# A decoder layer on eight cores: x loaded in rows of tokens, turned and scaled at once by TensorE, and the modulation moved to ScalarE

## The chip, the cores and the metric

The kernel runs on the 8 cores of one Trainium2 chip, each with its own program. The metric is device time in microseconds of the slowest core. Each core has five engines: PE (TensorE; its weight loads are PEld), DVE (VectorE), ACT (ScalarE), POOL (GpSimd) and SP, which here only issues DMA. They run their own instructions in order and meet at semaphores.

## What is computed

One layer of a decoder, in float32: a modulated RMS norm, a hybrid mixer (sparse attention beside a state-space mixer), an MLP. Only its first lines matter here:

```python
def _normalize(x):
    xf = x.astype(jnp.float32)
    return xf * lax.rsqrt(jnp.mean(xf * xf, axis=-1, keepdims=True) + EPS)
...
    c_act = jax.nn.silu(c)
    for layer in range(DEPTH):
        mod = (c_act @ ada_w[layer] + ada_b[layer])[:, None, :]
        sh_m, sc_m, gt_m, sh_f, sc_f, gt_f = jnp.split(mod, N_MOD, axis=-1)
        h = rms_norm(x, norm_g[layer, 0]) * (1 + sc_m) + sh_m
        y = hybrid_mixer(h, w_in[layer], kv_norm_g[layer], ...)
```

x has 1024 tokens of 1024 features. So h = x / norm(token) * gain(feature) + shift(feature), and everything after it is products of h with weights.

## The kernel before

Every core owns 128 query tokens (core c those from 128 c on) and computes h for all tokens up to its own, at the end of a frame of 1024 tokens whose front is zero. A product is done in three passes of float32r: each operand is split into a rounded part (`_hi`) and what is left (`_lo`), and hi·hi, hi·lo and lo·hi are added in PSUM. h is kept feature by feature: `h_hi` and `h_lo` have 128 features on the partitions, 8 slices k of features, and 1024 tokens along the free dimension. P is 128, KT and NT are 8.

What the start of the program does, in the code before:

- SP loads c, x (`x_t`, transposed by the host, 8 slices of 512 KB), `vec`, `consts` (the identity and three masks, 256 KB), then the modulation weights `ada0` (8 slices of 1 MB; slice k makes shift and scale of the features of slice k), `small_raw` after the first of them, and `rows`. All stand in one queue.
- The norms: ScalarE squares each slice of x (L1022), TensorE sums over features with a column of ones, the sums are copied, turned into columns, rooted, and spread over all partitions by 8 products with the identity (`rms`).
- VectorE multiplies `ada0[k]` with silu(c) and sums along the row (`ada_dot`, L1289, two per slice: shift and scale); `make_gain` (L1295) makes the gain of slice k and counts `mod_ready`.
- For each slice k, VectorE computes x_t = x · gain · rms (L1316), ScalarE adds the shift and rounds (L1063, `h_hi`), VectorE takes the rest (L1320, `h_lo`), and POOL multiplies the last three tokens of every tile but the last with `valid` (L648, 21 elements of `h_hi` and of `h_lo`: "the masks"). VectorE's dots for the next slice stand between its operations.
- `small` on TensorE: as soon as slice k is masked (`h_split`), 24 matmuls multiply it with the 360 columns of `small_hi` and `small_lo` (the latent of keys and values, the index key, dt); one bank of PSUM for each of the 8 tiles of tokens.
- ScalarE squares the results of a tile as it is done; VectorE adds eps (L1336, 128x4), waits for the root and reads the banks of tiles 0 and 1. Then they are free for the first conv product.

From there a list, ORDER, fixes what each engine does in which order: steps U 0 and U 1 (conv products of unit n, with the weights `xw_hi`, `xw_lo`; L682 is the line of all matmuls), QI (index queries, from the first four weight units in `ring`), KQ, and so on. ScalarE rounds the conv weights (`xw_high`, L1042), POOL makes their lower part (`xw_low`, L612), and `h_own` (L654) behind the first two of them. In the kernel before, the first two `xw_high` stand between slices 4, 5 and 6 on ScalarE. SP's queue loads xw 0 and 1 when the first gain is there, the first four ring units when `small_lo` is made, and the rest by ORDER.

Of the kernel before, what the change touches and what calls it, by code (L numbers as in the profile page):

```python
# [12 lines left out]
P = 128  # L13
# [216 lines left out]

ADA_UNITS = 4 * KT
# [17 lines left out]
def build_program(nc):  # L249
# [6 lines left out]
    d_xt = dram("xt", KT, P, SEQ)  # L256
# [31 lines left out]
    h_lo = place("h_lo", [P, KT, SEQ], F32R)  # L288
    mask2 = place("mask2", [P, SEQ], F32, H_AT)
# [58 lines left out]
    x_t = place("x_t", [P, KT, SEQ])  # L348
# [29 lines left out]
    x_sq = [place(f"x_sq{i}", [P, SEQ], F32, CK_AT + 4 * K * i) for i in range(2)]  # L378
    SCORE_AT = at[0]
    score = place("score", [P, SEQ])  # L380
    rms = place("rms", [P, SEQ], F32, CK_AT + 8 * K)
# [24 lines left out]
    top8 = place("top8", [P, 8])  # L406
    att_stat = place("att_stat", [P, 2, 4])
# [3 lines left out]
    one_col, one_row = unit_tile[:, 0:1], unit_tile[0:1, :]  # L411
# [15 lines left out]
    with ctx:  # L427
        ps = ctx.enter_context(nc.psum_tensor("ps", [P, 8, 512], F32))

        def sem(name):  # L430
# [7 lines left out]
        xt_in = [sem(f"xt_in{k}") for k in range(KT)]  # L438
# [54 lines left out]

        def conv_tap(u, s):
# [13 lines left out]
        def _(sp):  # L508
# [22 lines left out]
            for k in range(KT):  # L531
                sp.dma_start(x_t[:, k, :], d_xt[k]).then_inc(xt_in[k], 16)
            sp.dma_start(vec[:, :], d_vec).then_inc(vec_in, 16)
            sp.dma_start(consts[:, :], d_consts).then_inc(consts_in, 16)
            for k in range(KT):
                sp.dma_start(ada0[k].rearrange("p a b -> p (a b)"), d_ada0[k]).then_inc(ada0_in[k], 16)
                if k == 0:
                    sp.dma_start(small_raw[:, :, :], d_small).then_inc(small_in, 16)
            sp.dma_start(rows[:, :], d_rows).then_inc(rows_in, 16)
# [7 lines left out]
            sp.wait_ge(xn_ready, KT)  # L547
# [58 lines left out]
        def _(pool):  # L606
# [8 lines left out]
            def ada_unit(i):  # L615
# [26 lines left out]
            pool.wait_ge(vec_in, 16)  # L642
            valid = vec[:, V_VALID:V_VALID + NT - 1].rearrange("p (t o) -> p t o", o=1).broadcast_to([P, NT - 1, TAPS - 1])
            for k in range(KT):
                pool.wait_ge(h_low_by_dve, k + 1)
                for part in (h_hi, h_lo):
                    ends = part[:, k, 0:OWN0].rearrange("p (t s) -> p t s", s=P)[:, :, P - TAPS + 1:P]
                    nc.gpsimd.tensor_tensor(ends, ends.bitcast(F32), valid, ALU.mult).then_inc(h_low if part is h_hi else h_split, 1)  # L648
                pool.wait_ge(h_low, k + 1)
# [3 lines left out]
            pool.wait_ge(h_split, KT)  # L653
# [26 lines left out]
        def _(pe):  # L680
# [54 lines left out]
            pe.wait_ge(rstd_ready, 1)
# [981 lines left out]
```

## Time and profile before

| | us |
|---|---|
| median of 3 runs | 691.48 (690.83 to 751.0) |
| the profiled execution, whole | 693.1 |
| its span (slowest core, number 5) | 691.3 |
| spans of the other cores | 684.1 to 691.2 |
| busy: PE / DVE / ACT / POOL | 640.2 / 517.5 / 374.9 / 154.6 |

How to read it: a row of a timeline gives start and duration in us from the span's start, engine, line, operation, and out<-in with the shape. Behind it, in brackets, stands how long the engine had been idle and what ended that. The chain of waits is followed back from the last instruction: at each step to what released it. Matmuls overlap, so a matmul's duration is longer than the distance to the next one.

### The profile page before, as it was taken

Reading aid. Unit: us, or ns where it says so; the run is one execution under the profiler, and the core shown is the slowest. Engines: PE = TensorE matmul, PEld = TensorE weight load, DVE = VectorE, ACT = ScalarE, POOL = GpSimd, SP = SyncE. Lnnn points to the kernel's source line nnn. Section 1 sums busy time; section 2 is a strip of 40 time slices with the busy share of each in tenths; the row PEclk is TensorE's granted clock in tenths of the full one; section 3 lists DMA queues with packets and bytes.
Section 4 is the critical chain, followed back from the end, with each engine's and each line's share of the span. In section 5 each row is a group of like instructions: output and inputs, shape, how many; then the busy total and the mean of one; then the engine's idle time right before and its main releaser. Section 6 shows DMA issues by size and latency. Waiting matters only on the chain.

```text
span 691.3 us, 8228 instructions; the slowest of 8 cores (684.1 to 691.3 us)
## 1 busy us (share of the span) xinstructions
PE 640.2 (93%) x3082; PEld 514.0 (74%) x3082; DVE 517.5 (75%) x642; ACT 374.9 (54%) x448; POOL 154.6 (22%) x84
## 2 busy tenths in 40 slices
PE   7658799999989999999999988998999998899996
PEld 1357777888766878788877877786788885688885
DVE  0399657759768695887759698688886569899996
ACT  5523453554462444724341477587565565688884
POOL 0122511146754458427511000000010000000000
PEclk9869999999999999999999999999999999999999
DMA  8994302122454145423350289487364499599991
GB/s 225 339 325 141 92 16 106 31 92 91 133 175 149 32 152 155 124 87 103 114 210 1 64 267 319 176 301 243 122 204 169 128 327 341 181 299 341 335 340 75
DMA packets 32449, 123.19 MB, mean 178 GB/s; under 512 B 3605, under 2 KB 3861, under 8 KB 31002
## 3 DMA queue, kind: packets, MB, share of 16 engines
q1 hardware_dynamic: 32410, 122.67, 53.7%
q8 instruction: 25, 0.41, 0.3%
q14 instruction: 14, 0.11, 0.1%
HBM read 122.13 MB, written 0.52 MB: 177 GB/s over the span
## 4 chain that ended last, share of the span: by engine, by line
PE 68%; DVE 16%; ACT 4%; DMA 4%; issue 3%; POOL 2%; SPq 1%; DVEq 0%; ACTq 0%; POOLq 0%
PE ps L682 65%; DMA ada<-ada 3%; DVE ada L1289 3%; DVE conv L1383 1%; DVE h_lo L1320 1%; DVE x_t L1316 1%; PE ps L844 1%; POOL ada_sum L623 1%; DVE part_lo L592 1%; PE ps L927 1%; ACT part_hi L1058 1%; DMA ada_in_t<-ada_rest 1%; DVE score L1359 1%; DVE conv L1385 1%; DVE top L1357 1%
## 5 line engine op out<-in xcount | busy, mean ns | idle before, releaser
L1058 ACT CAST part_hi<-ring 128x1024 fp32r<-128x1024 f32 x136 | 140.9, 1052 | 33.3 <-PE ps L682 31.1
L682 PE MATMUL ps<-h_hi,xw_hi 128*128 128x512 f32 (+1 forms) x352 | 137.6, 391 | 3.2 <-DVE dt L1347 2.9
L682 PE MATMUL ps<-h_lo,xw_hi 128*128 128x512 f32 (+1 forms) x352 | 134.9, 383 | 0.0
L682 PE MATMUL ps<-h_hi,xw_lo 128*128 128x512 f32 (+1 forms) x352 | 108.8, 383 | 0.0
L1383 DVE SCALAR_TENSOR_TENSOR conv<-ps,vec_sb,conv 128x1023 f32<-128x1023 f32 (+2 forms) x48 | 54.0, 1125 | 53.2 <-ACT conv L1120 52.3
L592 DVE TENSOR_TENSOR part_lo<-ring,part_hi 128x1024 fp32r<-128x1024 f32 x68 | 81.4, 1220 | 13.1 <-ACT part_hi L1058 11.6
L592 DVE TENSOR_TENSOR low_extra<-ring,part_hi 128x1024 fp32r<-128x1024 f32 x68 | 80.9, 1218 | 7.6 <-ACT part_hi L1058 6.6
L612 POOL TENSOR_TENSOR xw_lo<-xw_raw,xw_hi 128x1024 fp32r<-128x1024 f32 x24 | 57.3, 2387 | 107.5 <-ACT xw_hi L1042 107.5
L682 PEld LDWEIGHTS ps<-h_hi,xw_hi 128*128 128x128 f32 x352 | 67.2, 191 | 15.6 <-issue 3.1
L623 POOL TENSOR_TENSOR ada_sum<-ada_sum,ada_in_t 128x1024 f32<-128x1024 f32 x28 | 67.0, 2392 | 47.1 <-ACT ada_in_t L1048 45.2
L682 PEld LDWEIGHTS ps<-h_hi,xw_lo 128*128 128x128 f32 x352 | 67.1, 191 | 13.1
L682 PEld LDWEIGHTS ps<-h_lo,xw_hi 128*128 128x128 f32 x352 | 67.3, 191 | 11.9
L1120 ACT ACTIVATE conv<-ps,vec_sb 128x1024 f32<-128x1024 f32 (+1 forms) x24 | 23.7, 988 | 77.1 <-PE ps L682 77.0
L1096 ACT ACTIVATE conv<-conv,vec_sb 128x1024 f32<-128x1024 f32 x16 | 18.4, 1153 | 43.5 <-DVE conv L1385 43.5
L1289 DVE CUSTOM_DVE_ANT_0 ada<-ada,c_row_sb,vec_sb 128x1024 f32<-128x1024 f32 x16 | 21.6, 1353 | 26.1 <-DMA ada<-ada 26.1
L1357 DVE MAX8 top<-score 128x8 f32<-128x1024 f32 x32 | 39.2, 1225 | 0.8
L1359 DVE MATCH_REPLACE8 score<-top,score 128x1024 f32<-128x1024 f32 x32 | 38.7, 1209 | 0.0
L682 PE MATMUL ps<-small_hi,h_hi 128*128 128x360 f32 x64 | 22.7, 355 | 15.1 <-POOL h_lo L648 14.8
L682 PE MATMUL ps<-part_hi,own_hi 128*128 128x512 f32 x80 | 32.5, 407 | 2.3 <-DVE low_extra L592 2.3
L1048 ACT ACTIVATE ada_in_t<-ada_in_t,c_act 128x1024 f32<-128x1024 f32 x28 | 30.8, 1138 | 6.0 <-DMA ada_in_t<-ada_rest 6.0
L682 PE MATMUL ps<-part_hi,own_lo 128*128 128x512 f32 x80 | 31.7, 396 | 0.0
L675 POOL TENSOR_TENSOR y_t_lo<-y_tm,y_t_hi 128x512 fp32r<-128x512 f32 x4 | 5.4, 1356 | 114.0 <-ACT y_t_hi L1187 114.0
(290 smaller groups left out, 1319.5 us busy)
## 6 DMA issues: line engine op xcount, KB each, us to landing
ring<-w_units SPq DMA_DIRECT2D x140, 512.0 KB, 7.5
ada_in_t<-ada_rest SPq DMA_DIRECT2D x32, 512.0 KB, 3.9
xw_raw<-w_conv SPq DMA_DIRECT2D x24, 512.0 KB, 4.7
ada<-ada SPq DMA_DIRECT2D x8, 1024.0 KB, 28.6
x_t<-xt SPq DMA_DIRECT2D x8, 512.0 KB, 10.7
small_raw<-w_small SPq DMA_DIRECT2D x1, 1440.0 KB, 20.8
w_uk_sb<-w_uk_t SPq DMA_DIRECT2D x1, 1024.0 KB, 10.7
w_uv_sb<-w_uv_r SPq DMA_DIRECT2D x1, 1024.0 KB, 7.4
```

The source lines that it names most:

```text
L592: engine.tensor_tensor(part_lo[s][:, :, :], ring_of(n)[:, :, :], part_hi[s][:, :, :].bitcast(F32), ALU.subtract).then_inc(unit_low[low_sid ...
L612: nc.gpsimd.tensor_tensor(xw_lo[s][:, :, :], xw_raw[s][:, :, :], xw_hi[s][:, :, :].bitcast(F32), ALU.subtract).then_inc(xw_split, 1)
L623: nc.gpsimd.tensor_tensor(ada_sum[b][:, :], ada_sum[b][:, :], ada_in_t[i % 2][:, :], ALU.add).then_inc(ada_added, 1)
L682: return nc.tensor.matmul(o, a, b, start=start, stop=stop)
L1048: nc.scalar.activation(t if k else ada_sum[b][:, :], t, ACT.Copy, scale=c_act[:, k:k + 1]).then_inc(ada_scaled, 1)
L1058: nc.scalar.copy(part_hi[n % PARTS][:, :, :], ring_of(n)[:, :, :]).then_inc(unit_rounded, 1)
L1096: nc.scalar.activation(dst, src, ACT.Silu, bias=bias).then_inc(silu_done, 1)
L1120: nc.scalar.activation(o, src, ACT.Copy, scale=vec[:, V_CW + TAPS * i + TAPS - 1:V_CW + TAPS * (i + 1)]).then_inc(tap_done, 1)
L1289: V.add(ve.tensor_tensor_reduce(out=ada0[k][:, part, :], in0=ada0[k][:, part, :], in1=c_row[:, :], scale=1.0, scalar=ada_bias[:, c], op0=A ...
L1357: ve.max(top8[:, :], score[:, :]).then_inc(topk_step, 1)
L1359: ve.match_replace(score[:, :], top8[:, :], score[:, :], TAKEN).then_inc(topk_step, 1)
L1383: V.link(ve.scalar_tensor_tensor(o, src, w, o, ALU.mult, ALU.add))
```

## The change

- x is loaded in rows of tokens (`x_tm`, 8 tiles of 128 tokens and 1024 features). Each tile's square sum is one ScalarE operation with an accumulator, its root a second one. VectorE takes the reciprocal and multiplies it into the identity: a diagonal of the tile's norms (`turn_diag`).
- TensorE multiplies every 128x128 block of x with that diagonal. The product is the block turned to features on partitions and scaled by the norms. There are 64 such blocks: slices 0 to 3 tile by tile, as x comes in, then slices 4 to 7 one after the other, each when its pair of PSUM banks is free again.
- ScalarE copies slices 1, 2, 5, 6, 7 out of PSUM and VectorE slices 3 and 4; slice 0 is read from PSUM. ScalarE then does the whole modulation, h_full = xn · gain + shift (L1038), and rounds it (L1041). VectorE only takes the rest (L1348), without `x_t`.
- The masks go from POOL to VectorE (L1351). The half of `small_lo` that POOL made goes to VectorE too, in quarters (L1341), and `small_raw` is loaded in two halves.
- `xw_high` of units 0 and 1 follows slice 7 on ScalarE. `rows` goes behind xw 0 and 1 on SP's queue, and the identity is loaded ahead of x, the other three blocks of `consts` behind the first slice of `ada0`.
- The small product of slice 0 takes the tiles in the order in which their banks are read.

```diff
@@ sync @@
             sp.dma_start(c_in[:, :], d_c_row).then_inc(c_row_in, 16)
-            for k in range(KT):
-                sp.dma_start(x_t[:, k, :], d_xt[k]).then_inc(xt_in[k], 16)
+            sp.dma_start(ident, d_consts[:, 0:P]).then_inc(consts_in, 16)
+            for t in range(NT):
+                sp.dma_start(x_tm[:, t, :], d_x[t]).then_inc(x_in[t], 16)
             sp.dma_start(vec[:, :], d_vec).then_inc(vec_in, 16)
-            sp.dma_start(consts[:, :], d_consts).then_inc(consts_in, 16)
...
-            sp.dma_start(rows[:, :], d_rows).then_inc(rows_in, 16)
             sp.wait_ge(mod_ready, 1)
             load_xw(0)
             load_xw(1)
-            sp.wait_ge(small_split, 1)
-            sp.wait_ge(small_split_by_dve, 1)
+            sp.dma_start(rows[:, :], d_rows).then_inc(rows_in, 16)
+            sp.wait_ge(small_split_by_dve, 4)
             for n in range(FIRST_SPLIT):
                 load_unit(n)
@@ tensor @@
+            def turn_scaled(k, t):
+
+                b = 2 * XN_BANK[k] + t // 4
+                return mm(ps[:, b, t % 4 * P:t % 4 * P + P], x_tm[:, t, k * P:(k + 1) * P], turn_diag[:, t, :], start=True, stop=True)
...
             for t in range(NT):
-                ins = mm(ps[:, t // 4, (t % 4) * P:(t % 4 + 1) * P], stat[:, S_VR + t:S_VR + t + 1].broadcast_to([P, P]), ident,
-                         start=True, stop=True)
-            ins.then_inc(rms_done, 1)
+                pe.wait_ge(diag_made, t + 1)
+                for k in range(4):
+                    ins = turn_scaled(k, t)
+            ins.then_inc(xn_turned, 1)
+            for k in range(4, KT):
+                pe.wait_ge(*((xn_by_act, 1), (xn_by_act, 2), (xn_by_dve, 1), (h_made, 1))[k - 4])
+                for t in range(NT):
+                    ins = turn_scaled(k, t)
+                ins.then_inc(xn_turned, 1)
...
             for k in range(KT):
-                pe.wait_ge(h_split, k + 1)
-                pe.wait_ge(small_split if k < KT // 2 else small_split_by_dve, 1)
-                for t in range(NT):
+                pe.wait_ge(h_split, 2 * k + 2)
+                pe.wait_ge(small_split_by_dve, k // 2 + 1)
+                for t in range(NT) if k else FIRST_TILES:
...
@@ scalar @@
+            for t in range(NT):
+                act.wait_ge(x_in[t], 16)
+                v = stat[:, S_V + t:S_V + t + 1]
+                A.link(nc.scalar.activation(x_sq[:, :], x_tm[:, t, :], ACT.Square, accum_out=v))
+                nc.scalar.activation(v, v, ACT.Sqrt, scale=1.0 / D, bias=eps_col[:, :]).then_inc(root_ready, 1)
...
+            def h_slice(k):
+
+                act.wait_ge(mod_ready, k + 1)
...
+                nc.scalar.activation(tiles_of(dst) if k >= 4 else dst, src, ACT.Identity, scale=gain[:, k:k + 1],
+                                     bias=mod0[:, 2 * k:2 * k + 1]).then_inc(h_made, 1)
+                act.wait_ge(h_made, k + 1)
+                nc.scalar.copy(h_hi[:, k, :], dst).then_inc(h_rounded, 1)
+
+            xn_copy(1)
+            xn_copy(2)
+            h_slice(0)
...
+            small_high(0)
+            for k in (5, 6, 7):
+                xn_copy(k)
+            for k in range(1, KT):
+                h_slice(k)
+                if k < 4:
+                    small_high(k)
+            xw_high(0)
+            xw_high(1)
@@ vector @@
+            for t in range(NT):
+                dve.wait_ge(root_ready, t + 1)
+                r = stat[:, S_VR + t:S_VR + t + 1]
+                V.link(ve.reciprocal(r, stat[:, S_V + t:S_V + t + 1]))
+                ve.tensor_scalar(turn_diag[:, t, :], ident, r, None, ALU.mult).then_inc(diag_made, 1)
...
+            ve.tensor_copy(xn(3), two(2 * XN_BANK[3])).then_inc(xn_by_dve, 1)
+            dve.wait_ge(xn_turned, 2)
+            ve.tensor_copy(xn(4), tiles_of(two(2 * XN_BANK[4]))).then_inc(xn_by_dve, 1)
...
+            def h_low(k):
+
                 dve.wait_ge(h_rounded, k + 1)
...
+                V.link(ve.tensor_tensor(h_lo[:, k, :], h_full[:, k, :], h_hi[:, k, :].bitcast(F32), ALU.subtract))
+                for part in (h_hi, h_lo):
+                    ends = part[:, k, 0:OWN0].rearrange("p (t s) -> p t s", s=P)[:, :, P - TAPS + 1:P]
+                    ve.tensor_tensor(ends, ends.bitcast(F32), valid, ALU.mult).then_inc(h_split, 1)
+
+            h_low(0)
+            small_low(0)
+            for k in range(1, KT):
+                ada_dot(k, 0)
+                ada_dot(k, 1)
+                make_gain(k)
+                if k > 1:
+                    h_low(k - 1)
+                if k in (2, 4, 6):
+                    small_low(k // 2)
+            h_low(KT - 1)
```

Where the order of instructions moves, at three places. On VectorE, one round of the loop over slices, before (a dot of `ada` is one ISA row, the row behind it reads its accumulator):

```order
L1316 SCALAR_TENSOR_TENSOR x_t<-x_t,gain,rms 128x1024 [waits mod_ready]
L1289 ISA ada_2_99,mod_188<-ada_2_99,c_row_sb,vec_sb 128x1024 [waits ada0_in2]
L1289 ISA mod_188 128x1
L1320 SCALAR_TENSOR_TENSOR h_lo<-x_t,mod_188,h_hi 128x1024 [waits h_rounded]
L1289 ISA ada_2_99,mod_188<-ada_2_99,c_row_sb,vec_sb 128x1024
L1289 ISA mod_188 128x1
L1295 SCALAR_TENSOR_TENSOR gain<-mod_188,vec_sb 128x1 [waits dve_own]
```

The same round in the change, at the dots of slice 3:

```order
L1310 ISA ada_3_101,mod_189<-ada_3_101,c_row_sb,vec_sb 128x1024 [waits ada0_in3]
L1310 ISA mod_189 128x1
L1310 ISA ada_3_101,mod_189<-ada_3_101,c_row_sb,vec_sb 128x1024
L1310 ISA mod_189 128x1
L1316 SCALAR_TENSOR_TENSOR gain<-mod_189,vec_sb 128x1 [waits dve_own]
L1348 TENSOR_TENSOR h_lo<-h_full,h_hi 128x1024 [waits h_rounded,mod_ready]
L1351 TENSOR_TENSOR h_hi<-h_hi,vec_sb 128x7x3 [waits dve_own]
L1351 TENSOR_TENSOR h_lo<-h_lo,vec_sb 128x7x3
```

The `x_t` operation is gone, two masks have come, and the low part taken in a round is that of the slice before. On ScalarE, in the change, from the two first copies of turned slices on:

```order
L1029 COPY h_full<-ps 128x1024 [waits xn_turned] x2
L1038 ACTIVATE h_full<-ps,mod_189,gain 128x1024 [waits mod_ready]
L1041 CAST h_hi<-h_full 128x1024 [waits h_made]
L1050 CAST small_hi<-small_raw 128x720 [waits small_in]
L1029 COPY x_tm<-ps 128x8x128 [waits xn_turned] x3
L1038 ACTIVATE h_full<-h_full,mod_189,gain 128x1024 [waits xn_by_act,mod_ready]
L1041 CAST h_hi<-h_full 128x1024 [waits h_made]
```

Slice 1 is modulated (the second L1038) only behind the three copies of slices 5 to 7. On POOL, before, the first rows behind its start (the pair of masks stands 8 times, then the conv weights):

```order
L626 TENSOR_TENSOR small_lo<-small_raw,small_hi 128x1440 [waits small_rounded]
L648 TENSOR_TENSOR h_hi<-h_hi,vec_sb 128x7x3 [waits h_low_by_dve,vec_in]
L648 TENSOR_TENSOR h_lo<-h_lo,vec_sb 128x7x3
L648 TENSOR_TENSOR h_hi<-h_hi,vec_sb 128x7x3 [waits h_low_by_dve,h_low]
L648 TENSOR_TENSOR h_lo<-h_lo,vec_sb 128x7x3
```

And in the change:

```order
L624 TENSOR_TENSOR xw_lo_94<-xw_raw_90,xw_hi_92 128x1024 [waits xw_rounded]
L624 TENSOR_TENSOR xw_lo_95<-xw_raw_91,xw_hi_93 128x1024 [waits xw_rounded]
L654 TENSOR_TENSOR h_own<-h_hi,h_lo 128x1024 [waits h_split]
L624 TENSOR_TENSOR xw_lo_94<-xw_raw_90,xw_hi_92 128x1024 [waits x_done,xw_rounded]
L661 COPY own_hi<-h_hi 128x1024
```

POOL's first work is now the lower part of the conv weights, which waits for ScalarE's `xw_high` alone, and no longer for the masks.

## Rows read from the trace of the kernel before

**Rows 1.** The page: its first line, and the chain's shares by engine

```profile
span 691.3 us, 8228 instructions; the slowest of 8 cores (684.1 to 691.3 us)
...
PE 68%; DVE 16%; ACT 4%; DMA 4%; issue 3%; POOL 2%; SPq 1%; DVEq 0%; ACTq 0%; POOLq 0%
```

**Rows 2.** The chain of waits in order of time, 0 to 130: start, us, what

```profile
8.54 23.42 DMA ada<-ada
...
77.19 0.78 PE ps L682 x3
...
79.90 1.96 DVE stat L1336
...
84.32 22.10 PE ps L682 x88
```

**Rows 3.** Timeline of DVE, 51 to 57: start, us, instruction

```profile
51.74 1.28 DVE L1316 SCALAR_TENSOR_TENSOR x_t<-x_t,gain,rms 128x1024 f32<-128x1024 f32 x1
52.95 1.28 DVE L1289 CUSTOM_DVE_ANT_0 ada<-ada,c_row_sb,vec_sb 128x1024 f32<-128x1024 f32 x1
...
54.25 1.28 DVE L1320 SCALAR_TENSOR_TENSOR h_lo<-x_t,mod,h_hi 128x1024 fp32r<-128x1024 f32 x1
...
56.77 0.16 DVE L1295 SCALAR_TENSOR_TENSOR gain<-mod,vec_sb 128x1 f32<-128x1 f32 x1
56.97 1.28 DVE L1316 SCALAR_TENSOR_TENSOR x_t<-x_t,gain,rms 128x1024 f32<-128x1024 f32 x1
```

**Rows 4.** Timeline of PE: sums, spreading, one slice's small product, U 0's first matmul

```profile
15.33 8.74 PE L682 MATMUL ps<-x_sq,unit_tile 128*1 128x512 f32 x20 [0.34 <-ACT x_sq L1022]
...
27.94 2.56 PE L682 MATMUL ps<-consts_sb,stat 128*128 128x128 f32 x16 [0.83 <-DVE stat L1307]
...
57.08 0.43 PE L682 MATMUL ps<-small_hi,h_hi 128*128 128x360 f32 x1 [0.96 <-POOL h_lo L648]
...
61.01 0.33 PE L682 MATMUL ps<-small_hi,h_lo 128*128 128x360 f32 x1
...
84.32 0.77 PE L682 MATMUL ps<-h_hi,xw_hi 128*128 128x512 f32 x1 [2.86 <-DVE dt L1347]
```

**Rows 5.** Tiles x_t and ada: durations in ns min/median/max, first and last start

```profile
L1022 ACT ACTIVATE x_sq<-x_t x8: 1046/1057/1057, 6.2 to 20.7; 128x1024 f32<-128x1024 f32 x8
...
L1289 DVE CUSTOM_DVE_ANT_0 ada<-ada,c_row_sb,vec_sb x16: 1233/1279/2507, 24.1 to 71.2; 128x1024 f32<-128x1024 f32 x16
L536 SPq DMA_DIRECT2D ada<-ada x8: 474/1102/3051, 7.3 to 16.5; - x8
...
DMA to landing us min/median/max: 16.7/28.6/34.0
```

**Rows 6.** Groups by line and shape: count, busy us, mean ns, idle before

```profile
L592 DVE TENSOR_TENSOR part_lo<-ring,part_hi 128x1024 fp32r<-128x1024 f32 x68 | 81.4, 1220 | 13.1 <-ACT part_hi L1058 11.6
...
L1594 DVE TENSOR_SCALAR diag<-consts_sb,stat 128x128 f32<-128x128 f32 x1 | 0.3, 286 | 0.0
...
L1042 ACT CAST xw_hi<-xw_raw 128x1024 fp32r<-128x1024 f32 x24 | 25.0, 1040 | 0.0
...
L1034 ACT COPY rms<-ps 128x1024 f32<-128x1024 f32 x1 | 1.0, 1013 | 0.3 <-PE ps L682 0.3
```

**Rows 7.** Timelines of DVE and POOL where both work: masks, xw_lo, h_own

```profile
39.43 1.65 DVE L1326 TENSOR_TENSOR small_lo<-small_raw,small_hi 128x1440 fp32r<-128x1440 f32 x1
...
39.67 1.50 POOL L648 TENSOR_TENSOR h_hi<-h_hi,vec_sb 128x21 fp32r<-128x21 f32 x1 [6.15 <-DVE h_lo L1320]
...
76.74 0.22 POOL L648 TENSOR_TENSOR h_hi<-h_hi,vec_sb 128x21 fp32r<-128x21 f32 x1 [3.99 <-DVE h_lo L1320]
...
77.10 4.73 POOL L612 TENSOR_TENSOR xw_lo<-xw_raw,xw_hi 128x1024 fp32r<-128x1024 f32 x2
81.79 2.35 POOL L654 TENSOR_TENSOR h_own<-h_hi,h_lo 128x1024 f32<-128x1024 f32 x1
```

**Rows 8.** Window 80 to 90: busy by engine, then PEclk, DMA share, GB/s

```profile
80.00:90.00 10.00, 7.14 (x28) 5.80 (x27) 8.77 (x34) 5.22 (x28) 4.13 (x2) 0.83 0.38 106
```

More of the change, by code:

```diff
@@ L229 @@
 SMALL_BANK = (0, 1, 4, 5, 6, 7, 2, 3)
+XN_BANK = (0, 1, 2, 3, 1, 2, 3, 0)
+FIRST_TILES = (6, 7, 2, 3, 4, 5, 0, 1)
 ADA_UNITS = 4 * KT
@@ L288, in build_program @@
     h_lo = place("h_lo", [P, KT, SEQ], F32R)
+    h_full = place("h_full", [P, KT, SEQ], F32, H_AT + 32 * K)
     mask2 = place("mask2", [P, SEQ], F32, H_AT)
@@ L347, in build_program @@
     E_AT = at[0]
-    x_t = place("x_t", [P, KT, SEQ])
+    x_tm = place("x_tm", [P, NT, D])
     xw_tok = place("xw_tok", [P, NT - 1, DG], F32, E_AT)
@@ L377, in build_program @@
     ckv_lo = place("ckv_lo", [P, NT, R], F32R, CK_AT)
-    x_sq = [place(f"x_sq{i}", [P, SEQ], F32, CK_AT + 4 * K * i) for i in range(2)]
+    x_sq = place("x_sq", [P, D], F32, CK_AT)
+    turn_diag = place("turn_diag", [P, NT, P], F32, CK_AT + 4 * K)
     SCORE_AT = at[0]
     score = place("score", [P, SEQ])
-    rms = place("rms", [P, SEQ], F32, CK_AT + 8 * K)
     OWN_AT = at[0]
@@ L406, in build_program @@
     top8 = place("top8", [P, 8])
+    eps_col = place("eps_col", [P, 1])
     att_stat = place("att_stat", [P, 2, 4])
@@ L437, in build_program @@
             sem(n) for n in ("uk_in", "uv_in", "mask2_in", "bias_in", "norm_in", "out_stored"))
-        xt_in = [sem(f"xt_in{k}") for k in range(KT)]
+        x_in = [sem(f"x_in{t}") for t in range(NT)]
         ada0_in = [sem(f"ada0_in{k}") for k in range(KT)]
@@ L639, in seg_low @@
                                         ALU.mult).then_inc(seg_low_ready, 1)
[L642 to L649, printed above, removed]
             xw_low(0)
             xw_low(1)
-            pool.wait_ge(h_split, KT)
+            pool.wait_ge(h_split, 2 * KT)
             nc.gpsimd.tensor_tensor(h_own[:, :, :], h_hi[:, :, OWN0:SEQ].bitcast(F32), h_lo[:, :, OWN0:SEQ].bitcast(F32),
@@ L1014, in _ @@
             A = Count(act, act_own)
-            for k in range(KT):
-                if k == 3:
-                    act.wait_ge(c_spread, 1)
-                    nc.scalar.activation(c_row[:, :], two(4), ACT.Silu).then_inc(c_row_ready, 1)
-                act.wait_ge(xt_in[k], 16)
-                if k >= 2:
-                    act.wait_ge(sums_step, k - 1)
-                nc.scalar.activation(x_sq[k % 2][:, :], x_t[:, k, :], ACT.Square).then_inc(sq_ready, 1)
-            act.wait_ge(sums_step, KT)
@@ L1024, in _ @@
-            nc.scalar.copy(rms[0:1, :], two(0)[0:1, :]).then_inc(sums_copied, 1)
-            act.wait_ge(var_ready, 1)
-            nc.scalar.activation(stat[:, S_V:S_V + NT], stat[:, S_V:S_V + NT], ACT.Sqrt).then_inc(root_ready, 1)
-            act.wait_ge(small_in, 16)
-            for j in range(2):
-                c = slice(j * KT // 2, (j + 1) * KT // 2)
+            act.wait_ge(c_spread, 1)
+            nc.scalar.activation(c_row[:, :], two(4), ACT.Silu).then_inc(c_row_ready, 1)
+            act.wait_ge(one_ready, 2)
@@ L1031, in _, with small_high @@
+            xn_copy(1)
+            xn_copy(2)
+            h_slice(0)
+            def small_high(j):
+                act.wait_ge(small_in if j < 2 else small_late_in, 16)
+                c = slice(2 * j, 2 * j + 2)
                 nc.scalar.copy(small_hi[:, c, :], small_raw[:, c, :]).then_inc(small_rounded, 1)
-                if j == 0:
-                    act.wait_ge(rms_done, 1)
-                    nc.scalar.copy(rms[:, :], two(0)).then_inc(rms_ready, 1)
             def xw_high(u):
```

96 lines of the change are left out of this document (38 added, 58 removed).

## The prediction

> **What bounds the kernel now.** First the page: span 691.3 us, with 68% of the chain that ended last on PE and 16% on DVE [rows 1]. The change touches only what stands ahead of the first conv product (step U 0), so next comes the chain in order of time [rows 2]: a transfer of ada until 32, then VectorE work piece upon piece, TensorE at 77.19, a small VectorE operation that takes 1.96 us at 79.90, and the first matmul of U 0 at 84.32, from where 22.10 us of the chain are TensorE's alone. VectorE's timeline shows why it lasted until 77: one slice of h costs a cycle of 5.23 us, from the x_t operation at 51.74 to the next at 56.97 [rows 3]: x_t 1.28, a dot of ada, h_lo 1.28, a second dot, gain. TensorE's 24 small products of that slice run from 57.08 to 61.34 and then wait [rows 4]; it follows VectorE. Whatever lets U 0 start a microsecond earlier is worth that microsecond at the end. The profiled execution took 693.1 us, its span 691.3; the median of the runs is 691.48. A gain found in the trace is taken off that median.
>
> **The head: from x to the first slice.** All times are from the span's start. The last Square began at 20.7, held by TensorE's sums, so x was in by then [rows 5]; x keeps its place in the queue, with 64 KB of the identity ahead of it. I take 20.4. Square 1.06; accumulator and root have no row of this form (between gain's 0.16 [rows 3] and another Square), I take 0.4; reciprocal 0.2; the diagonal 0.29 [rows 6]: 22.3.
>
> No row shows a turned block of x. Eight products of 128 columns with their weight loads, 16 instructions, took 2.56, 0.32 each; the sums, 512 columns wide, took 8.74 for ten, 0.87 each or 0.22 per 128 columns [rows 4]. At the lower of TensorE's two levels the latter doubles to 0.44 (estimate). Bounds 0.22 and 0.44; I take 0.32, the row of the same shape. Four blocks of the last tile: 23.6. Two ScalarE copies out of PSUM at 1.01 [rows 6]: 25.6.
>
> Meanwhile slice 0 of ada, read from 24.1 [rows 5], lands earlier because 192 KB of constants now follow it. The second slice landed at 31.96 [rows 2], the last at 16.5+34.0 = 50.5 [rows 5]: six in 18.5, 3.1 us per MB, so 0.6 earlier: 23.5. Two dots (1.30 from start to start, 52.95 to 54.25) and gain 0.2 [rows 3]: 26.3. ScalarE then modulates slice 0 (I take 1.1, between the 1.01 of a copy and the 1.06 of a Square [rows 5, 6]) and rounds it, 1.04 [rows 6]: 28.5. VectorE copies two turned slices (no row; 0.7 to 1.22, I take the 1.22 of the plain 1024-element operation [rows 6]): 28.8, so this ends last. Slice 0's low part 1.22, two masks of 21 elements at 0.2 (between 0.16 [rows 3] and POOL's 0.22 [rows 7]): 30.4. A quarter of small_lo, half of the 1.65 for half of it [rows 7]: **31.2**.
>
> **A wait that is added.** On ScalarE, in order, the copies of slices 5 to 7 stand ahead of the modulation of slice 1. They wait for 32 blocks that TensorE starts when the first copy frees its bank, at 24.6. At 0.32 these end at 34.8 and the last copy at 35.9; modulating and rounding, 2.2 more, gives 38.1. VectorE wants slice 1 at 31.2 plus two pairs of dots with gain (2.8 each: 5.23 less x_t and h_lo at 1.2 from start to start), 36.8. So it waits 1.3. At 0.22 the wait is nothing (the last copy ends by 32.6, gain 1 comes at 34.0), at 0.44 it is 5.2 (last copy at 39.8).
>
> **The loop.** A slice now costs VectorE 5.23, less the x_t operation that ScalarE takes over (1.28), less 0.06 for the plainer low part (1.22 for 1.28), plus two masks (0.4): 4.29. Six such, one round without a low part (2.8), three quarters of small_lo (2.5): 31.0. Cover: ScalarE needs 2.2 per slice and 0.7 for a quarter; ada's slice 3, at 31.96+6.2 = 38.2, is read at 40.4, and later ones have more slack. The rows tensor, moved behind ada and 1 MB of xw on SP's queue, lands at about 54 by the same rate, read after 70. The first ring units now wait for the last quarter of small_lo, near 59; 2 MB take 6 us, and QI reads them after U 0 and U 1. So slice 6 is masked at 31.2+31.0+1.3 = 63.5. Gain 7 came 1.6 before; 2.2 of ScalarE, so slice 7's low part runs from 64.1 to 65.3.
>
> **The tail, where the masks moved to VectorE meet POOL.** ScalarE rounds the two xw units right behind slice 7, so POOL's first xw_lo is ready at 65.2, just when the masks come. The rows: POOL's mask that began at 39.67, inside a VectorE operation of 1.65 from 39.43, took 1.50 and ended with it; alone it takes 0.22. VectorE's operation of 1.96 ended at 81.86 [rows 2], just as POOL's pair from 77.10 did (81.83) [rows 7]. I therefore let POOL take the gap after the low part: mask one waits until 67.7 (a pair takes 4.73), mask two for the second xw_lo: 70.2. Bounds: none (65.7) and both.
> The Trainium skill, SBUF — State Buffer, section "Who interferes with whom", says the same as a rule: a vector instruction with two SBUF inputs and a GpSimd one that reads SBUF block each other for the whole instruction, whichever started first. By it both masks can wait, and the forecast's sum stands; the 0.2 per mask of the loop alone would bring U 0 forward by 1 to 3 us, as POOL's h_own then falls before or behind the small operation.
>
> TensorE ends slice 6 at 67.5 and idles until 70.2. Before, 2.86 us without work ahead of U 0 [rows 4] left the granted clock at 0.83 over 80 to 90, 3.4 us at the lower level [rows 8]. I let the last slice pay that: 5.3 instead of 4.0, so 75.5. Before, VectorE's small operation came 2.71 after the slice's start and U 0 2.46 after its end [rows 2]. Here it comes about 3.0 after (two tiles at the lower level), 73.2, takes 0.16, POOL's h_own being over (70.2+2.35 [rows 7]), and U 0 starts at **75.8**, 8.5 earlier. It starts with no idle stretch ahead, so the 1.5 that it lost before (3 us at half) is won: **10.0 in all**. Nothing behind U 0 is changed. 691.5 - 10.0 = **681.5**.
>
> **Rivals.**
> *A: the masks slip through and TensorE turns at its upper level.* No wait of 1.3; masks done at 64.4; the last slice is then set by TensorE (slice 6 from 62.2 to 66.2) and ends at 70.2. The small operation, due 2.71 after 66.2, at 68.9, finds the second xw_lo just over (68.7) and U 0 starts near 71.5: 12.8, with 1.5 for the clock 14.3: 677. For it: TensorE has work from 10 us on and ran the later sums at 0.22 per 128 columns [rows 4]. Against: [rows 7].
> *B: TensorE turns at its lower level.* The wait is 5.2: 3.9 less gain, 685.4. For it: four blocks per arriving tile leave it idle for much of each interval. Against: 64 blocks are some 20 us of work, without long gaps from 22 on.
> *C: the gain is absorbed.* If a later stage waited for something that doesn't move, little would be left: 689 to 691. Against: the unbroken 22.10 of TensorE [rows 2], and no transfer behind it is tied to a clock time.
> *D: slower than before.* ScalarE's queue: everything behind the copies of slices 5 to 7 shifts by 32 times what a block costs above 0.32. The gain is gone at 0.63 a block, twice the row; at 0.75 the time is 681.5 + 32 x 0.43 = 695. Only weight loads that nothing hides would do that; the 2.56 of the row contains them.
>
> **How the numbers follow.** Forecast 0.46, from 678.5 to 684 by the mask waits and the copies; A 0.25; B 0.17; C 0.08; D 0.04. The range reaches down into A and up over B: 676.5 to 687. Two per cent, about what a measurement of this kernel can tell from no change, is 13.8 us: below 677.7. Two thirds of A and a little of the forecast lie there: faster 0.20. Above 705 lies only a part of D and what I don't see: slower 0.03. Same 0.77.
>
> **What would show it.** In the profile after: U 0's first matmul near 75.8 (84.3 before); VectorE's round near 4.3 without an x_t operation; the turn, eight blocks near 2.6 us; an idle VectorE ahead of slice 1's low part; a stretched mask of slice 7 beside POOL's xw_lo. The forecast is wrong if turned blocks cost 0.5 or more, if the round stays near 5.2, or if U 0 moves and the end doesn't.

## The result, and the profile after

| | before | after |
|---|---|---|
| median, us | 692.8 (10 runs) | 681.83 (9 runs) |
| ratio after/before | | 0.9856, 95% interval 0.9831 to 0.988 |
| the profiled execution, whole / span | 693.1 / 691.3 | 680.6 / 678.8 |
| first matmul of U 0 on core 5 / on core 2 | 84.3 / 83.9 | 73.6 / 72.3 |

The change makes the kernel 1.44% faster, 11.0 us by the medians; 681.5 had been forecast. The slowest core of the profiled execution is now number 2, so the rows below are core 2's where nothing else is said. On core 2 of the kernel before, VectorE's first dot began at 23.74 and U 0 at 83.88.

The page's first line and the chain's shares, which answer to [rows 1]:

```profile
span 678.8 us, 8397 instructions; the slowest of 8 cores (670.3 to 678.8 us)
...
PE 68%; DVE 17%; ACT 4%; DMA 4%; issue 3%; POOL 2%; SPq 1%; DVEq 0%; ACTq 0%; POOLq 0%
```

The chain of waits in order of time (start, us, what), which answers to [rows 2]:

```profile
6.94 16.05 DMA ada<-ada
...
23.16 1.28 DVE ada L1310
...
61.58 1.24 DVE h_lo L1348
62.83 2.25 DVE h_hi L1351
...
67.94 1.86 DVE stat L1370
...
72.26 22.34 PE ps L682 x88
```

The transfer of ada is on it until 23, not until 32; TensorE's sums, their turn and spread are gone. Two VectorE operations that need 0.2 us take 2.25 and 1.86, at 62.83 and 67.94. VectorE's timeline over one round (start, us, engine, line, operation, tiles and shapes) answers to [rows 3]:

```profile
50.06 1.22 DVE L1348 TENSOR_TENSOR h_lo<-h_full,h_hi 128x1024 fp32r<-128x1024 f32 x1
51.32 0.18 DVE L1351 TENSOR_TENSOR h_hi<-h_hi,vec_sb 128x21 fp32r<-128x21 f32 x1
51.42 0.17 DVE L1351 TENSOR_TENSOR h_lo<-h_lo,vec_sb 128x21 fp32r<-128x21 f32 x1
51.51 1.27 DVE L1310 CUSTOM_DVE_ANT_0 ada<-ada,c_row_sb,vec_sb 128x1024 f32<-128x1024 f32 x1
...
54.23 1.23 DVE L1348 TENSOR_TENSOR h_lo<-h_full,h_hi 128x1024 fp32r<-128x1024 f32 x1
```

A round is 4.17 us (50.06 to 54.23), where it was 5.23. The account of VectorE on core 2, from its first dot to the end of the last low part or mask, start to start:

| us | before | after |
|---|---|---|
| from, to | 23.74, 76.14 | 23.16, 65.18 |
| idle | 7.0 | 0.8 |
| dots and gains | 24.1 | 21.8 |
| x_t | 9.8 | 0 |
| low parts of h | 9.7 | 10.1 |
| low part of the small weights | 1.6 | 3.3 |
| masks (2.1 of them the stall at 62.83) | 0 | 3.8 |
| two copies, norms | 0.3 | 2.3 |
| all | 52.4 | 42.0 |

So of the 11.6 us that U 0 comes earlier on this core, 0.6 is the earlier first dot, 10.4 this stretch (6.2 less idle, 4.2 less work), 0.7 what lies behind it. Before, VectorE waited 1.4 us for the sums, 2.9 for the second slice of ada, and twice 1.2 for ScalarE's h_hi; now it works without a break until ScalarE's last slice, and that slice of ada lands behind other work. The table's work holds stalls behind POOL on both sides: before, the dot that followed the 2.9 us took 2.83 us beside POOL's half of `small_lo`, 1.55 more than the others, and the change took that operation off POOL; after, there are the 2.1 of the mask. Without these stalls the work is 4.7 less. Core 2, before:

```profile
31.34 2.83 DVE L1289 CUSTOM_DVE_ANT_0 ada<-ada,c_row_sb,vec_sb 128x1024 f32<-128x1024 f32 x1 [2.89 <-DMA ada<-ada]
```

```profile
29.86 3.22 POOL L626 TENSOR_TENSOR small_lo<-small_raw,small_hi 128x1440 fp32r<-128x1440 f32 x1 [29.42 <-ACT small_hi L1031]
```

How much of the 6.2 us of idle time goes to each part of the new load order (identity first, `rows` later, `small_raw` in halves) no run separates.

The tail, VectorE and POOL (in brackets: idle before, and what ended it), which answers to [rows 7]:

```profile
61.58 1.22 DVE L1348 TENSOR_TENSOR h_lo<-h_full,h_hi 128x1024 fp32r<-128x1024 f32 x1 [0.83 <-ACT h_hi L1041]
62.83 2.25 DVE L1351 TENSOR_TENSOR h_hi<-h_hi,vec_sb 128x21 fp32r<-128x21 f32 x1
65.01 0.17 DVE L1351 TENSOR_TENSOR h_lo<-h_lo,vec_sb 128x21 fp32r<-128x21 f32 x1
67.94 1.85 DVE L1370 TENSOR_SCALAR stat<-stat 128x4 f32<-128x4 f32 x1 [2.76 <-ACTq L1099]
```

```profile
62.58 4.85 POOL L624 TENSOR_TENSOR xw_lo<-xw_raw,xw_hi 128x1024 fp32r<-128x1024 f32 x2 [62.13 <-ACT xw_hi L1059]
67.38 2.38 POOL L654 TENSOR_TENSOR h_own<-h_hi,h_lo 128x1024 f32<-128x1024 f32 x1
```

TensorE: the turned blocks, slice 7's product, U 0 ([rows 4]), and the window 70 to 80 (us, busy and count of PE, PEld, DVE, ACT, POOL, then PEclk, DMA share, GB/s; [rows 8]):

```profile
23.95 7.41 PE L682 MATMUL ps<-turn_diag,x_tm 128*128 128x128 f32 x64 [1.10 <-ACT h_full L1029]
...
65.23 0.43 PE L682 MATMUL ps<-small_hi,h_hi 128*128 128x360 f32 x1 [0.16 <-DVE h_lo L1351]
...
72.26 0.47 PE L682 MATMUL ps<-h_hi,xw_hi 128*128 128x512 f32 x1 [2.76 <-DVE dt L1381]
```

```profile
70.00:80.00 10.00, 7.74 (x27) 6.26 (x28) 8.78 (x41) 5.13 (x29) 0.00 (x0) 0.83 0.10 40
```

32 blocks take 7.41, 0.23 each. Ahead of U 0 TensorE still pauses for 2.76 us, and its granted clock is 0.83 over 70 to 80, as it was over 80 to 90 before. That is so on six of the eight cores.

In the second and third of the three sets of experiments some cores were held at a lower clock in nearly every execution, so mean spans below are those of cores with a mean granted clock of at least 0.968 ("undisturbed"), beside the same of the kernel before in the same set.

### The profile page after: what moved, and what is told of

The parts are those of the page before. It is cut to its first block, busy times and chain, and to the rows that moved or that the text cites. A ratio compares the mean times of both kernels' runs of the same rounds, so it can differ in the third digit from the quotient of the medians.

```text
span 678.8 us, 8397 instructions; the slowest of 8 cores (670.3 to 678.8 us)
## 1 busy us (share of the span) xinstructions
PE 635.0 (94%) x3146; PEld 522.7 (77%) x3146; DVE 517.5 (76%) x670; ACT 388.1 (57%) x475; POOL 141.7 (21%) x67
## 4 chain that ended last, share of the span: by engine, by line
PE 68%; DVE 17%; ACT 4%; DMA 4%; issue 3%; POOL 2%; SPq 1%; DVEq 0%; ACTq 0%; POOLq 0%
PE ps L682 65%; DVE ada L1310 3%; DMA ada<-ada 2%; DVE conv L1417 2%; POOL ada_sum L635 1%; PE ps L846 1%; DVE h_lo L1348 1%; DMA ring<-w_units 1%; DVE part_lo L604 1%; PE ps L929 1%; ACT part_hi L1075 1%; DVE score L1393 1%; DVE conv L1419 1%; DVE top L1391 1%; POOL xw_lo L624 1%
## 5 line engine op out<-in xcount | busy, mean ns | idle before, releaser
L1419 DVE SCALAR_TENSOR_TENSOR conv<-ps,vec_sb,conv 128x1021 f32<-128x1021 f32 (+1 forms) x24 | 27.0, 1126 | 0.9
L682 PE MATMUL ps<-part_hi,h_t_hi 128*128 128x512 f32 x64 | 25.2, 395 | 2.2 <-DVE h_t_lo L1584 2.2
```

Of the source, the lines that this page charges most:

```text
L682: return nc.tensor.matmul(o, a, b, start=start, stop=stop)
L1419: ve.scalar_tensor_tensor(o, src, w, o, ALU.mult, ALU.add).then_inc(conv_done, 1)
```

## The experiments

All are edits of the changed kernel, except e12. The expectations count them as the table does (e3 is the third experiment). They ran in three sets, each beside the kernel before: e1 to e4, e5 to e8, e9 to e12. The changed kernel was in none of them: its mean span, 675.7, is from the runs of the result. It is 11.0 below the 686.7 of the kernel before in the first set, as the medians of the result are 11.0 apart. "Behind the first dot" is from VectorE's first dot to U 0's first matmul, on core 2, or on the undisturbed core that is named.

| kernel | U 0 behind the first dot | time |
|---|---|---|
| before | 60.1 | 692.8 |
| changed | 49.1 | 681.8 |
| e1 masks on POOL | 48.2 | 683.0 |
| e2 POOL's order | 47.2 | 679.0 |
| e3 extra operation | 56.9 | 687.1 (one run), mean span 682.2 |
| e4 late first dot | 50.0, the dot 6.1 later | 689.4, mean span 683.3 |
| e5 turn twice | 60.6 | mean span 684.9 (before: 685.3) |
| e6 modulation on VectorE | 54.5 | mean span 679.5 (before: 685.3) |
| e7 short matmuls | 49.5 | mean span 674.2, of six (before: 685.3) |
| e9 the same again | 49.2 (core 5) | mean span 675.5 (before: 685.2) |
| e8 masks on POOL, POOL's order | 47.5 | mean span 671.5 (before: 685.3) |
| e10 the same again | 47.1 (core 4) | mean span 672.3 (before: 685.2) |
| e11 POOL's order again | 47.0 (core 4) | mean span 672.6 (before: 685.2) |
| e12 POOL's order in the kernel before | 58.0 | mean span 683.3 (before: 685.2) |

**Is it the length of VectorE's rounds?** (e3) An operation of x_t's size in each round but the first:

```diff
                 make_gain(k)
+                ve.scalar_tensor_tensor(x_sq[:, :], c_row[:, :], gain[:, k:k + 1], c_row[:, :], ALU.mult, ALU.mult)
                 if k > 1:
```

> Adds to each of VectorE's rounds 1 to 7 one operation of the size that x_t had (1.28 us, its result is not used). Theory: VectorE's work per round sets the stretch as soon as it is over TensorE's 4.27 us: rounds of 5.4 us, slice 7 masked 8 us later, U 0 of core 2 at 79 to 81 us, time 688 to 690 us. Rival: the gain was all in the head, and the rounds were hidden behind TensorE or ScalarE: U 0 at 72 to 75 us, time 682 to 685 us.

VectorE's timeline of that kernel:

```profile
42.59 1.28 DVE L1359 SCALAR_TENSOR_TENSOR x_sq<-c_row_sb,gain 128x1024 f32<-128x1024 f32 x1
43.79 1.22 DVE L1348 TENSOR_TENSOR h_lo<-h_full,h_hi 128x1024 fp32r<-128x1024 f32 x1
...
47.95 1.28 DVE L1359 SCALAR_TENSOR_TENSOR x_sq<-c_row_sb,gain 128x1024 f32<-128x1024 f32 x1
49.15 1.22 DVE L1348 TENSOR_TENSOR h_lo<-h_full,h_hi 128x1024 fp32r<-128x1024 f32 x1
```

The round is 5.36 (43.79 to 49.15). Seven operations at 1.20 from start to start are 8.4; U 0 came at 79.32, 7.8 further behind the first dot, and the mean span is 6.5 longer. The theory holds at U 0. The one time, 687.1, is a little below the range: the small operation no longer met POOL (0.17 instead of 1.85) and TensorE paused only 1.08.

**Is it the start of the stretch?** (e4) The first dot waits for ada's second slice:

```diff
+            dve.wait_ge(ada0_in[1], 16)
             ada_dot(0, 0)
```

> VectorE's first dot waits for the second slice of the modulation weights instead of the first, so that its stretch starts some 4 to 5 us later; no work is added. Theory: the start of this stretch carries through to U 0 nearly whole: U 0 of core 2 at 76 to 77 us, time 685.5 to 686.5 us. Rival: ScalarE's copies or the turn on TensorE set the pace of the head; then the delay is half hidden, U 0 at 72.3 to 74.5 us, time 682 to 684 us.

VectorE's timeline:

```profile
29.23 1.28 DVE L1310 CUSTOM_DVE_ANT_0 ada<-ada,c_row_sb,vec_sb 128x1024 f32<-128x1024 f32 x1 [8.66 <-DMA ada<-ada]
...
42.84 1.22 DVE L1349 TENSOR_TENSOR h_lo<-h_full,h_hi 128x1024 fp32r<-128x1024 f32 x1 [0.89 <-ACT h_hi L1041]
```

That slice landed later than I had taken: 6.1 us were lost, not 4 to 5. U 0 came 6.9 later (79.19) and the kernel took 689.4, 7.6 more (ratio to before 0.9952, 0.9934 to 0.997). Nothing hid the delay; it even grew by the 0.9 that VectorE waited at 42.84, since ScalarE's last copy was late too.

**The same on ScalarE or VectorE?** (e6) The modulation back on VectorE:

```diff
-                nc.scalar.activation(tiles_of(dst) if k >= 4 else dst, src, ACT.Identity, scale=gain[:, k:k + 1],
-                                     bias=mod0[:, 2 * k:2 * k + 1]).then_inc(h_made, 1)
+                ve.tensor_scalar(tiles_of(dst) if k >= 4 else dst, src, gain[:, k:k + 1], mod0[:, 2 * k:2 * k + 1],
+                                 ALU.mult, ALU.add).then_inc(h_made, 1)
```

> The modulation goes from ScalarE to VectorE (gain and shift in one operation per slice), ScalarE only rounds: one part of the change undone. Theory: VectorE sets the stretch, so its 8 operations of 0.7 to 1.25 us carry through like the extra operation of the third experiment (0.85 of their length): U 0 of core 2 4 to 8 us later, at 76 to 80 us, time 686 to 690 us. Rival: ScalarE's two operations in a row (2.3 us from gain to rounding) are as long a path as VectorE's share, and it is a wash: U 0 at 71.5 to 73.5 us, time 681 to 683 us.

The instructions of tile h_full (count: ns min/median/max, first and last start):

```profile
L1330 DVE TENSOR_SCALAR h_full<-x_tm,gain,mod x4: 811/812/814, 48.7 to 65.0; 128x1024 f32<-128x1024 f32 x4
...
L1330 DVE TENSOR_SCALAR h_full<-ps,gain,mod x1: 1344/1344/1344, 26.2 to 26.2; 128x1024 f32<-128x1024 f32 x1
```

Seven of 0.81 and one of 1.34 are 7.0 us. U 0 came 5.4 further behind the first dot on core 2, and 5.4 and 6.3 on the two undisturbed cores (5 and 4); the mean span is 5.8 below the kernel before, where the changed kernel's is 11.0 below. The theory holds: the modulation is worth its place on ScalarE.

**What does a block of the turn cost, and who hides it?** (e5) Each block computed twice:

```diff
+                    turn_scaled(k, t)
                     ins = turn_scaled(k, t)
```

> Every turned block is computed twice, so a block costs twice its 0.23 us (0.29 us in the first half). Theory: the last four slices' turn paces ScalarE's copies 5 to 7 (one per 1.85 us, so one per 3.7 us here), slice 1 on ScalarE stands behind them, and VectorE then waits for slice 1: the prediction's wait, which the kernel as it is just misses. The last copy starts at about 38 us instead of 31.4, VectorE waits some 5 us ahead of h_low of slice 1 and U 0 of core 2 comes at 77 to 78 us, time 686 to 687.5 us. Rival: the turn lies beside VectorE's dots with room to spare, U 0 by 73.5 us, time up to 683 us.

TensorE's and VectorE's timelines (TensorE's from 11 us on, so that four of the first half's matmuls are missing):

```profile
11.58 16.37 PE L682 MATMUL ps<-turn_diag,x_tm 128*128 128x128 f32 x124
29.05 14.56 PE L682 MATMUL ps<-turn_diag,x_tm 128*128 128x128 f32 x128 [1.10 <-ACT h_full L1031]
```

```profile
28.06 1.23 DVE L1335 COPY h_full<-ps 128x1024 f32<-128x1024 f32 x1 [2.58 <-PE ps L682]
32.93 1.23 DVE L1337 COPY x_tm<-ps 128x1024 f32<-128x1024 f32 x1 [3.65 <-PE ps L682]
...
46.99 1.23 DVE L1350 TENSOR_TENSOR h_lo<-h_full,h_hi 128x1024 fp32r<-128x1024 f32 x1 [5.25 <-ACT h_hi L1043]
```

The wait that was expected is there: 5.25 us ahead of slice 1's low part, and ScalarE's last copy began at 43.65. But U 0 came at 83.33, 11.1 later (11.5 further behind the first dot), twice what was expected. What I had left out is the first half of the turn: at twice the price the blocks of a tile, eight in some 2 us, no longer fit between two tiles, which come every 1.5 us, and TensorE was busy until 27.95, so VectorE waited 2.58 and 3.65 us for its two copies as well. At U 0 the gain over the kernel before was gone: 59.7 behind the first dot in the mean of all cores, against 60.0. At the end little was left: the mean span is 684.9, where the kernel before has 685.3 in this set and 686.7 in the first.

**The masks on POOL again** (e1), each behind its slice's low part as before:

```diff
+            for k in range(KT):
+                pool.wait_ge(h_low_by_dve, k + 1)
+                for part in (h_hi, h_lo):
...
+                    nc.gpsimd.tensor_tensor(ends, ends.bitcast(F32), valid, ALU.mult).then_inc(h_split, 1)
             xw_low(0)
```

> The masks go back to POOL, one part of the change undone. Theory: the head's earlier start and the missing x_t made the gain, and where the masks stand hardly matters, since from slice 1 on TensorE (4.27 us of products per slice) and VectorE (4.17 us per round) are about even: VectorE's rounds get 0.2 us shorter and its stall of 2.25 us at the mask of slice 7 goes, U 0 of core 2 at 71.5 to 72.3 us (72.26 now), time 680 to 682 us. Rival: taking the masks off POOL was itself part of the gain (handovers to POOL and back, or contention); then U 0 comes 2 us or more later and the time is 684 us or more.

683.0 us, ratio to before 0.9852 (0.9832 to 0.9872), against 0.9856 for the changed kernel; U 0 at 71.94 on core 2, and in the mean of all cores 49.2 behind the first dot, against 49.3. The time is 1.0 above the expected range and does not reach the rival's 684. So the theory holds at U 0, and where the masks stand made no difference that can be measured. The small operation still met `h_own` (1.34 us on core 2).

**POOL's order** (e2). The stalls at the mask and at the small operation:

```diff
+            pool.wait_ge(h_split, 2 * KT)
             xw_low(0)
+            pool.wait_ge(small_read, 2)
             xw_low(1)
-
-            pool.wait_ge(h_split, 2 * KT)
+            pool.wait_ge(small_read, NT)
             nc.gpsimd.tensor_tensor(h_own[:, :, :], ...
```

> Only POOL's order is changed: the first xw_lo waits for all masks, the second for the reads of the first two tiles, h_own for the reads of all tiles. Theory: the 2.25 us of the mask of slice 7 and the 1.85 us of the 128x4 operation at L1370 are VectorE waiting for POOL's operations in progress. The mask then takes 0.2 us (worth only some 0.2 us, since TensorE is busy with slice 6 until 65.07), L1370 takes 0.2 us and U 0 comes some 1.9 us earlier, at 70.3 to 70.6 us on core 2; time 679 to 680 us, and up to 1.5 us less where the shorter pause of TensorE keeps its clock up. Rival: these two durations have another cause (the semaphores, the profiler), and U 0 stays at 72.3 us, time 681.8 us.

VectorE's and POOL's timelines, and the window 70 to 80:

```profile
62.48 0.18 DVE L1352 TENSOR_TENSOR h_hi<-h_hi,vec_sb 128x21 fp32r<-128x21 f32 x1
...
67.14 0.17 DVE L1371 TENSOR_SCALAR stat<-stat 128x4 f32<-128x4 f32 x1 [4.39 <-ACTq L1100]
```

```profile
62.83 2.39 POOL L624 TENSOR_TENSOR xw_lo<-xw_raw,xw_hi 128x1024 fp32r<-128x1024 f32 x1 [62.38 <-DVE h_lo L1352]
69.71 2.40 POOL L624 TENSOR_TENSOR xw_lo<-xw_raw,xw_hi 128x1024 fp32r<-128x1024 f32 x1 [4.49 <-DVE dt L1382]
```

```profile
70.00:80.00 10.00, 10.00 (x45) 8.23 (x45) 7.29 (x32) 5.78 (x22) 4.75 (x2) 1.00 0.18 54
```

Mask and small operation took 0.18 and 0.17; U 0 came at 69.78, 1.9 nearer to the first dot, TensorE's pause was 1.09 and its clock stayed at 1.00. The time is 679.0, ratio to before 0.9796 (0.9779 to 0.9814): better than both kernels, in intervals that do not overlap (the kernel before had the same median, 692.8 and 692.9, beside both). Run again, as e11:

> The kernel of the second experiment (POOL's new order, masks on VectorE) again, beside the one above on the same chip. Theory: 678.5 to 679.5 us, U 0 47.2 us behind the first dot, clock at 1.00 from 70 to 80 us. Rival: the second experiment's time was chance, 681 to 682 us.

On the four undisturbed cores U 0 stood 47.0 us behind the first dot, clock 1.00; mean span 672.6, 12.6 below the kernel before (e2: 13.7 below, the changed kernel: 11.0). So it is better than the changed kernel again, by 1.6 to 2.7 in mean spans. The time expected, 678.5 to 679.5, could not be seen in this set.

**Both together** (e8, e10), masks on POOL and POOL's order:

> POOL's new order of the second experiment, with the masks on POOL as in the first. Theory: VectorE's stretch is 1.5 us shorter, but TensorE then sets most of it, so U 0 comes only some 0.2 to 0.5 us ahead of the second experiment's: 46.7 to 47.0 us behind VectorE's first dot, against 47.2 there and 49.1 in the changed kernel; time 678 to 679 us. Rival: each mask handed to POOL and back costs more than it saves: 48 us or more behind the first dot, time 680 us or more.

> The kernel of the eighth experiment (POOL's new order, masks on POOL) again, on another chip. Theory: U 0 some 0.2 to 0.5 us ahead of the second experiment's, 678 to 679 us. Rival: 680 us or more.

U 0 stood 47.1 to 48.3 us behind the first dot on e8's undisturbed cores, and 47.1 to 48.5 on e10's, against 47.0 on all four of e11; mean span 672.3 in e10 against 672.6 in e11, in the same set. The masks on POOL add nothing to it. The theory's 0.2 to 0.5 was not seen. The rival's 48 or more came on three of these ten cores, but not a loss in the span.

**TensorE's pause ahead of U 0** (e7, e9). Short matmuls into columns that nobody reads, ahead of the last tile:

```diff
                 for t in range(NT) if k else FIRST_TILES:
...
+                    if (k, t) == (KT - 1, NT - 1):
+                        for _ in range(16):
+                            mm(ps[:, SMALL_BANK[t], NSM:512], h_hi[:, k, 0:P], small_hi[:, k, 0:512 - NSM])
                     small(k, t)
```

> TensorE gets 16 short matmuls (152 columns, into columns that nobody reads) ahead of the last tile of slice 7, so that its pause ahead of U 0 shrinks from 2.8 to under 1.5 us; U 0's own start, which the other engines set, doesn't move. Theory: the pause is what lowers TensorE's clock in U 0 on six of the eight cores; without it the granted clock is 1.00 from 70 to 80 us on nearly all cores and the kernel is 1 to 1.6 us faster: 680.2 to 680.8 us at the same start of U 0. Rival: U 0's drop has nothing to do with this pause: clock of 0.83 in that stretch on six cores as before, time 681.8 us.

> The kernel of the seventh experiment (16 short matmuls ahead of the last tile of slice 7) again, on another chip, for a time that can be compared. Theory: U 0 starts as in the changed kernel (49.1 us behind VectorE's first dot) and the granted clock stays at 1.00 from 70 to 80 us: 680.2 to 680.8 us. Rival: the clock falls in U 0 as before, 681.8 us.

Core 5 of the second run, U 0's first matmul and the window:

```profile
72.00 0.47 PE L682 MATMUL ps<-h_hi,xw_hi 128*128 128x512 f32 x1 [0.98 <-DVE dt L1384]
```

```profile
70.00:80.00 10.00, 9.02 (x43) 7.41 (x43) 8.61 (x40) 5.14 (x28) 0.00 (x0) 1.00 0.05 21
```

With U 0 where it was and a pause of 1 us, the clock stayed at 1.00 on all undisturbed cores. So it was the pause, and not U 0's own work, after which it fell; a pause of 2.8 does not always lower it, as on two cores of the changed kernel it stayed at 1.00. From U 0's first matmul to the first of the index queries, with h_own, 13.6 us passed instead of 15.2. That these 1.6 us reach the end is not shown: the mean spans are 11.1 and 9.7 below the kernel before in their sets, no more than the changed kernel's 11.0, and the time expected could not be seen. In the same set as e9's 675.5, POOL's order (e11) has 672.6, so what that order gives is more than the clock. Further on the cores of one kernel part by up to 5.7 us (on the eight cores of the changed kernel the first product with own_hi starts 301.6 to 307.3 behind U 0), which I have not followed.

**The same order in the kernel before** (e12):

> The kernel before, with the same new order of POOL's first three operations. Theory: the stall of the 128x4 operation (1.96 us at 79.90) and the pause ahead of U 0 (2.86 us) are the same pair that the changed kernel kept: U 0 of core 2 at 82 us instead of 83.9, the clock at 1.00 from 80 to 90 us, time 688.5 to 690 us. Rival: the second half of xw_lo then comes too late for U 1, or the clock falls there anyway: 691 to 692.5 us.

```profile
78.14 0.17 DVE L1336 TENSOR_SCALAR stat<-stat 128x4 f32<-128x4 f32 x1 [3.31 <-ACTq L1078]
```

VectorE's row is core 2's. U 0 came 2.1 nearer to the first dot there (2.0 in the mean of all cores), its pause was 1.16 and the clock 1.00 over 80 to 90 on all eight cores (before: 0.83 on five). Mean span 683.3 against 685.2; the time expected could not be seen. The pair of stalls was the kernel's before the change; the change kept it.

## Why the prediction was right, and where not

The outer part of the mechanism held: VectorE's stretch gets shorter, U 0 moves, and the end moves with it (e3 and e4). 10.0 us were expected and 11.0 came, within the forecast's range. Inside the sum several steps failed. By its steps, with core 5's times, as in the prediction:

- *The head.* Last diagonal done at 22.27 (22.3 forecast), first dot 24.08 (23.5), slice 0's masks done at 30.66 (30.4). Right within 0.6.
- *A block at 0.32, and the wait that is added, 1.3.* This step failed. A block took 0.23, next to the lower bound of 0.22, and there the prediction's own condition says that nothing is waited for. In core 2's rows below ScalarE's last copy begins at 31.40, and then it is ScalarE that waits, for the gain; VectorE takes slice 1's low part without idle time. On core 5 it is the same, with the copy at 32.03 and the low part at 37.20.

```profile
31.40 1.02 ACT L1029 COPY x_tm<-ps 128x1024 f32<-128x1024 f32 x1 [0.71 <-PE ps L682]
33.19 1.24 ACT L1038 ACTIVATE h_full<-h_full,mod,gain 128x1024 f32<-128x1024 f32 x1 [0.78 <-DVE gain L1316]
```

```profile
35.92 1.22 DVE L1348 TENSOR_TENSOR h_lo<-h_full,h_hi 128x1024 fp32r<-128x1024 f32 x1
```

- *The loop at 4.29.* It took 4.17: the masks cost 0.19 for two, not 0.4. Slice 6 was masked at 62.0, not 63.5.
- *Both masks of slice 7 wait.* Half of this failed. Mask one waited, to 66.4, which cost next to nothing, since TensorE was busy with slice 6 (its own wait was 0.17). Mask two ran in 0.17 right behind it. The Trainium skill, SBUF — State Buffer, section "Who interferes with whom", says that a VectorE instruction with two inputs in SBUF and a GpSimd one that reads SBUF contend for a pair of ports, which one of them holds for its whole instruction. The trace agrees for the first mask: it took 2.26 us, about until POOL's first half was done (63.87 and 2.4). POOL's pair took 4.87 instead of 4.73, as if it had let the masks pass between its two instructions; why mask two got through is not shown. In e3 mask two did wait, 2.4 us, on two cores of eight, and in e5 and e6 on one.
- *The small operation takes 0.16, POOL's h_own being over.* This failed as a consequence: without the second wait it came early, at 69.23, met h_own, and took 1.88. The same section of the Trainium skill names tensor_scalar among the operations that can enter a two-port mode and then contend with GpSimd; this 128x4 operation, with one input, agrees, as its end falls on h_own's (71.11 and 71.09), and it took 0.17 where e2 held h_own back.
- *The last product at the lower level, 5.3.* Failed: 4.26, at the upper level (65.23 to 69.49 on core 2).
- *The 1.5 us of U 0's clock.* Failed: the stalled small operation left the pause at 2.8, and the clock fell on six of the eight cores (five before). The price was right (15.2 against 13.6).

At U 0 the errors are 2.2 to the good (73.6 for 75.8), the clock's 1.5 to the bad. Five steps were wrong, of which the masks' is the cause of two others, and their errors nearly cancelled. By these two alone 10.7 would have come. The forecast also started from a median of 691.48, and with ten runs the kernel before has 692.8. That the last line came within 0.3 us is luck.

Up to the small operation the run followed rival A more than the forecast: no wait for slice 1, the second mask at once, the last slice from 66.5 to 70.8 (66.2 to 70.2 in A). What A left out is `h_own`, on POOL right behind the second xw_lo: it held the small operation, and U 0 came at 73.6 and not at A's 71.5. With POOL's other order, 47.2 behind core 5's first dot, it would be 71.3. B did not happen: TensorE's granted clock is 1.00 from 10 to 32 us, the whole turn, on cores 2 and 5. C did not either: the gain was not absorbed (the start's delay reached the end whole). D's price fell short: at 0.46 a block, not 0.63, the gain at U 0 is gone, because the first 32 blocks count too.

## What to carry to other kernels

Where one engine's queue sets a stretch, write the account of that engine before and after, idle time and work apart: here 6 of 10 us were idle time, in waits for other engines and a transfer. Look into the work too: a row that is longer than others of its form (2.83 us for 1.28, 2.25 for 0.18) is a wait that no idle time shows. When a doubled cost is forecast, go through every place where the operation stands, those that lie hidden between arrivals too. After a stage has been shortened, look once more at which GpSimd instructions now fall beside VectorE's small ones: three waits in POOL's queue were worth another 2.9 us by the medians.

## What was not expected

- VectorE's 128x4 operation with a constant is held up as long as GpSimd's 128x1024 operation runs: 1.85 us for 0.17.
- Who gets through between two GpSimd instructions is not fixed: the second mask ran in 0.17 on all eight cores of the changed kernel and waited 2.4 us on two of eight in e3.
- A pause of 2.8 to 2.9 us of TensorE ahead of U 0 was followed by a lower clock on 25 of 31 cores (five of eight before, six of eight in the changed kernel, seven of eight in e4, all seven in e5), one of 2.2 to 2.3 on two of eleven undisturbed ones (e1, e3, e6), one of 1.2 or less on no undisturbed core.
- VectorE multiplies by a column and adds one, over 128x1024 elements, in 0.81 us from SBUF, and in 1.34 from PSUM (e6); subtracting two operands of that size takes 1.22.
